# First norm of the next tile between the SSD output products, x2 rows kept on chip, two output banks in the first scan

### Which function is being tuned?

```python
def encoder_layer(x, c, ...):
    sh1, sc1, gt1, sh2, sc2, gt2 = jnp.split(mod, 6, axis=-1)
    u = rms_norm(x, g_pre_mix) * (1 + sc1) + sh1            # the first norm
    proj = u @ w_in
    z, xbc, dt_raw, p, gates = jnp.split(proj, [SPLIT_Z, SPLIT_XBC, SPLIT_DT, SPLIT_POOL], axis=-1)
...
    y, h_final = ssd_chunked(xs, dt, a, bm, cm, h0g)        # the scan
...
    y_ssd = (yg.reshape(b, L, D_INNER) * g_ssd_norm.astype(f32)).astype(x.dtype) @ w_ssd_out
...
    mix = (gate_ssd * y_ssd + gate_pool * y_pool) @ w_o
    x = x + gt1 * rms_norm(mix, g_post_mix)                 # the x2 rows
    v = rms_norm(x, g_pre_mlp) * (1 + sc2) + sh2
    hdn = jnp.square(jax.nn.relu(v @ w_up))
    x = x + gt2 * rms_norm(hdn @ w_down, g_post_mlp)        # the finished rows
```

### What was edited?

The first norm of tile t+1 moves into the output products of tile t: its statistics come after the gates on ScalarE, scaling and eviction between the gatings on VectorE, the transposes after the pool products 1, 2, 4 and 5. The x2 rows are no longer written to memory and read again for the final addition: they stay in their buffer, the MLP result is added there, and the finished rows are stored; the transfer queue's order is rewritten for it. In the first scan the outputs alternate between banks 2 and 6, and the ring of banks for other products has two instead of three. Two casts of w_o weights in the first tile are issued after columns 1 and 3 instead of 3 and 5.

```diff
...
@@ -310,9 +309,6 @@
         r = t.row0 + t.offs[j]
         return yp_d[r:r + t.subs[j], :]
 
-    def x2_rows(t, j):
-        return x2_scr[t.row0 + t.offs[j]:t.row0 + t.offs[j] + t.subs[j], :]
-
     def steps():
 
         for it in range(-1, NT):
@@ -394,13 +390,12 @@
         return pre, [(rest[cut[2 * i]:cut[2 * i + 1]], rest[cut[2 * i + 1]:cut[2 * i + 2]]) for i in range(K)]
 
 
-    xseq = [("n", tiles[T], j) for T in range(min(2, NT)) for j in range(len(tiles[T].subs))]
+    xseq = [("n", tiles[0], j) for j in range(len(tiles[0].subs))]
     for t, t1, t2 in steps():
         if t is not None:
+            if t1 is not None:
+                xseq += [("n", t1, j) for j in range(len(t1.subs))]
             xseq += [("r", t, j) for j in range(len(t.subs))]
-            if t2 is not None:
-                xseq += [("n", t2, j) for j in range(len(t2.subs))]
-            xseq += [("f", t, j) for j in range(len(t.subs))]
     xidx = {(k_, t_.ti, j_): n for n, (k_, t_, j_) in enumerate(xseq)}
 
     def xb(kind, t, j):
@@ -432,15 +427,17 @@
 
         return s_t if n == 3 else s_sq
 
-    def n1_at(t, t2, i, phase):
-
-        m = i - (21 if t is None else 0)
-        return m // 3 if t2 is not None and m >= 0 and m % 3 == phase and m // 3 < len(t2.subs) else None
+    def y_bank(t, k):
+
+        return 2 if t is None and k % 2 else 6
 
     def head_at(t, i):
 
         return HEAD[(i - 2) // 3] if t is None and i >= 2 and (i - 2) % 3 == 0 and (i - 2) // 3 < len(HEAD) else None
 
+    N1T_AT = {1: 0, 2: 1, 4: 2, 5: 3}
+    N1_SCALE_AT = {0: 0, 1: 1, 2: 2, 3: 3}
+    N1_EVICT_AT = {2: 0, 3: 1, 5: 2, 6: 3}
     n_gat0 = fresh[("gat", 0)]
     n_so = fresh[("so", 0)]
     n_mlp = fresh[("up", 0)]
@@ -553,7 +550,7 @@
             for cc in cols:
                 feature(t, "gat", gb, W, cc, ("ge", t.ti, 4 * gb + cc))
 
-        def gates_and_output(t):
+        def gates_and_output(t, t1):
             T, TT = t.ti, t.n
             s = T == 0
             late = halves_late(t)
@@ -599,6 +596,8 @@
                     b = bank_for(("pl", T, dc), ("mB", T, dc))
                     product(b[:, 0:TT], [(wpool[:, gi * 2 + kc, (dc % 2) * 128:(dc % 2 + 1) * 128], pmT[gi * 2 + kc][:, 0:TT])
                                          for kc in range(2)]).then_inc(S["pl"], mark("pl", T, dc))
+                    if t1 is not None and dc in N1T_AT:
+                        norm_transposes(t1, N1T_AT[dc], "n1t", "xn1")
                 if s:
                     pe.wait_ge(S["yge"], at("yge", "S", 0, 1))
                     s_features(("s_so", cb), (), W, 16, 2, s_ygv, sb_so, 2 * cb)
@@ -751,7 +750,7 @@
 
         def scan_and_mlp(t, t1, t2):
             pre, slots = slots_of(t, t1)
-            banks(4 if t is not None else 3, 0)
+            banks(4 if t is not None else 2, 0)
             for u in pre[:2]:
                 unit(t, u)
             for q in groups(t1) if t1 is not None else []:
@@ -805,7 +804,7 @@
                 pe.wait_ge(S["Mg"], at("Mg", T, k))
                 if q is not smp:
                     pe.wait_ge(S["tte"], at("tte", T, 3, (len(t1.subs) - 1) // 2))
-                b = bank_at(6, ("y", T, k), ("ybf", T, k))
+                b = bank_at(y_bank(t, k), ("y", T, k), ("ybf", T, k))
                 e.matmul(b[0:nt, 0:256], lhsT=ident_b[0:nt, 0:nt], rhs=xg[0:nt, 1, :], start=True, stop=False)
                 for hh in range(4):
                     e.matmul(b[0:nt, hh * 64:(hh + 1) * 64], lhsT=Mg[0:nt, hh, 0:nt], rhs=q.xs[0:nt, j, g * 256 + hh * 64:g * 256 + (hh + 1) * 64],
@@ -830,9 +829,6 @@
                     y_transposes(q, j, half, bank_at(3 if t is None else 7, ("ygt", q.ti, j, half), ("yge", q.ti, j, half)))
                 for u in slots[i][0]:
                     unit(t, u)
-                nj_ = n1_at(t, t2, i, 2)
-                if nj_ is not None:
-                    norm_transposes(t2, nj_, "n1t", "xn1")
                 if i >= 1:
                     outputs(i - 1)
                 blk = head_at(t, i)
...
@@ -977,6 +973,8 @@
                 for gb in (2, 3):
                     gate_evict(t, gb)
                     s_gate_evict(gb)
+            for j in range(len(t1.subs)) if t1 is not None else ():
+                norm_stats(t1, j, 1)
             for j, nt in enumerate(t.subs):
                 act.wait_ge(S["ssa"], had("ssa", T - 1, tiles[T - 1].lj))
                 for ob in range(2):
...
...
@@ -1438,6 +1433,11 @@
                 dve.wait_ge(S["ge"], at("ge", T, 8 + dc))
                 e.scalar_tensor_tensor(out=Er[1][:, 0:TT], in0=bank[bk("pl", T, dc)][:, 0:TT], scalar=colp[:, C_PSC + dc:C_PSC + dc + 1],
                                        in1=gT[8 + dc][:, 0:TT], op0=ALU.mult, op1=ALU.mult).then_inc(S["mB"], mark("mB", T, dc))
+                if t1 is not None:
+                    if dc in N1_EVICT_AT:
+                        norm1_evict(t1, N1_EVICT_AT[dc])
+                    if dc in N1_SCALE_AT:
+                        norm_scale(t1, N1_SCALE_AT[dc], "xn1")
             for j, nt in enumerate(t.subs):
                 dve.wait_ge(S["sq"], at("sq", "o", T, j, 1))
                 dve.wait_ge(S["lnr"], had("lnr", "o", T - 1, tiles[T - 1].lj))
@@ -1641,7 +1641,7 @@
             def results(k):
                 q, j, g = t1.items[k]
                 n_ = q.subs[j]
-                b = bank[6]
+                b = bank[y_bank(t, k)]
                 hv = lambda a: a.rearrange("p (h d) -> p h d", d=HD)
                 dve.wait_ge(S["y"], at("y", T, k))
                 dve.wait_ge(S["ybf"], at("ybf", T, k - 1) if k else had("ybf", T - 1, lk0))
@@ -1689,15 +1689,6 @@
                 if i <= K:
                     for u in slots[i][0]:
                         unit(t, u)
-                    nj_ = n1_at(t, t2, i, 1)
-                    if nj_ is not None:
-                        norm_scale(t2, nj_, "xn1")
-                    nj_ = n1_at(t, t2, i, 2)
-                    if nj_ is not None:
-                        if t is None:
-                            for p in range(2):
-                                dve.wait_ge(S[f"gst{p}"], 32)
-                        norm1_evict(t2, nj_)
                     for u in slots[i][1]:
                         unit(t, u)
             if t is not None:
...
@@ -1814,8 +1805,8 @@
                 if T == 0 and dc == 0:
                     pool.wait_ge(S["sht1"], 16)
                 e.tensor_tensor(out=VT[:, dc, 0:TT], in0=Er[0][:, 0:TT], in1=Er[1][:, 0:TT], op=ALU.add).then_inc(S["mix"], mark("mix", T, dc))
-                if T == 0 and dc in (3, 5):
-                    cast_in(n_so + 4 + (dc - 3) // 2)
+                if T == 0 and dc in (1, 3):
+                    cast_in(n_so + 4 + dc // 2)
             for j, nt in enumerate(t.subs):
                 row = xb("r", t, j)
                 pool.wait_ge(S["res1"], at("res1", T, j, 1))
@@ -1824,9 +1815,10 @@
 
         def finish_rows(t, j):
             T, nt = t.ti, t.subs[j]
-            row = xb("f", t, j)
+            row = xb("r", t, j)
             pool.wait_ge(S["fm0"], at("fm0", T, j))
-            x_loaded(pool, "f", t, j)
+            pool.wait_ge(S["x2"], at("x2", T, j))
+            pool.wait_ge(S["xn2"], at("xn2", T, j))
             e.tensor_tensor(out=row[0:nt, 0:512], in0=row[0:nt, 0:512], in1=dn0[j][0:nt, :], op=ALU.add)
             e.tensor_tensor(out=row[0:nt, 512:1024], in0=row[0:nt, 512:1024], in1=ftail[j][0:nt, :], op=ALU.add).then_inc(
                 S["fin"], mark("fin", T, j))
@@ -1934,11 +1926,10 @@
             if n in stored or kind == "n":
                 return
             slot, nt = n % NX, t.subs[j]
-            sp.wait_ge(S["x2" if kind == "r" else "fin"], at("x2" if kind == "r" else "fin", t.ti, j))
+            sp.wait_ge(S["fin"], at("fin", t.ti, j))
             n_st[slot] += 1
             stored[n] = 16 * n_st[slot]
-            dst = x2_rows(t, j) if kind == "r" else y_rows(t, j)
-            e.dma_start(out=dst, in_=xbuf[slot][0:nt, :]).then_inc(S[f"xst{slot}"], 16)
+            e.dma_start(out=y_rows(t, j), in_=xbuf[slot][0:nt, :]).then_inc(S[f"xst{slot}"], 16)
 
         def x_upto(kind, t, j):
 
@@ -1957,16 +1948,7 @@
                     else:
                         store(n - NX)
                         sp.wait_ge(S[f"xst{n % NX}"], stored[n - NX])
-                        if pk == "r":
-                            sp.wait_ge(S["xn2"], at("xn2", pt_.ti, pj))
-                if kd == "f":
-                    m = xidx[("r", tt.ti, jj)]
-                    store(m)
-                    sp.wait_ge(S[f"xst{m % NX}"], stored[m])
-                    src = x2_rows(tt, jj)
-                else:
-                    src = x_rows(tt, jj)
-                e.dma_start(out=xbuf[n % NX][0:nt, :], in_=src).then_inc(S[f"xl{n % NX}"], 16)
+                e.dma_start(out=xbuf[n % NX][0:nt, :], in_=x_rows(tt, jj)).then_inc(S[f"xl{n % NX}"], 16)
 
         def gate_row_in(r):
 
@@ -1989,23 +1971,34 @@
```

(57 more changed lines are left out.)

### What did one profiled run look like?

One profiled execution on the slowest core, in us unless ns is written; L12 is line 12 of the kernel. 1 busy time (PEld: TensorE's weight loads), 2 busy tenths in 40 slices (PEclk: granted clock), 3 DMA queues, 4 the chain that ended last, 5 costly groups with the idle time before them and its releaser, 6 DMA issues.

```text
span 3057.9 us, 58969 instructions; the slowest of 8 cores (3046.7 to 3057.9 us)
## 1 busy us (share of the span) xinstructions
PE 2754.4 (90%) x17500; PEld 1419.2 (46%) x17810; DVE 1778.6 (58%) x3836; ACT 1487.5 (49%) x4060; POOL 1157.7 (38%) x1570
## 2 busy tenths in 40 slices
PE   3967779999999999999999999999999999998977
PEld 2434434555445544455445544455445544454433
DVE  4645628674387537775387536775387636764231
ACT  2545516654266534665266534665266534664231
POOL 1036631354504562155503562154503562154501
PEclk9976689999999999999999999999999999999989
DMA  9987485796553355433553345433553354343534
GB/s 194 229 158 150 111 200 179 175 213 174 195 187 132 130 185 186 151 121 125 194 185 132 132 163 202 146 132 117 197 190 132 132 165 180 119 155 135 186 135 142
DMA packets 83285, 494.23 MB, mean 162 GB/s; under 512 B 10256, under 2 KB 10768, under 8 KB 34960
## 3 DMA queue, kind: packets, MB, share of 16 engines
q1 hardware_dynamic: 75312, 435.32, 41.7%
q0 software_dynamic: 7664, 55.12, 11.4%
HBM read 466.59 MB, written 79.45 MB: 179 GB/s over the span
## 4 chain that ended last, share of the span: by engine, by line
PE 60%; DVE 12%; DMA 11%; issue 10%; ACT 5%; POOL 1%; SPq 0%; DVEq 0%; ACTq 0%; POOLq 0%
PE psf L498 36%; PE psf L737 13%; DMA yp<-s_xb 2%; DMA wb_xbc<-s_wsl 2%; DMA s_wsl<-wb_gat 2%; DMA s_wsl<-w_xbc 2%; PE psf L790 1%; DVE s_HD L1468 1%; PE psf L788 1%; DMA s_wsl<-w_ada 1%; PE psf L649 1%; DVE s_VT L1264 1%; DMA s_wsl<-wb_so 1%; DVE s_xn L1248 1%; DVE s_bc L1479 1%
## 5 line engine op out<-in xcount | busy, mean ns | idle before, releaser
L498 PE MATMUL psf<-s_uT,s_wsl 128*128 128x512 bf16 x3493 | 798.8, 385 | 78.9 <-DVE s_bc L1481 28.1
L498 PEld LDWEIGHTS psf<-s_uT,s_wsl 128*128 128x128 bf16 x3584 | 349.2, 99 | 507.5 <-issue 117.4
L498 PE MATMUL psf<-s_VT,s_wsl 128*128 128x512 bf16 x1964 | 466.1, 380 | 7.2 <-DVE s_VT L1264 2.8
L737 PE MATMUL psf<-s_wsl,s_HD 128*128 128x512 bf16 x1977 | 468.4, 380 | 3.9 <-issue 0.9
L1185 ACT ACTIVATE s_E<-psf,s_da 128x128 f32<-128x128 f32 x1024 | 291.9, 368 | 228.4 <-PE psf L790 225.7
L1851 POOL TENSOR_TENSOR s_xg<-s_xs_all,s_wts 128x256 bf16<-128x256 bf16 x256 | 162.3, 634 | 611.5 <-DVE s_wts L1624 611.1
L1873 POOL TENSOR_TENSOR s_zs_all<-s_ybf,s_zs_all 128x256 bf16<-128x256 bf16 x256 | 176.8, 691 | 504.3 <-DVE s_ybf L1657 504.1
L1638 DVE TENSOR_TENSOR s_Mg<-s_E,psf 128x512 bf16<-128x512 f32 (+1 forms) x264 | 176.5, 668 | 253.0 <-ACT s_E L1185 251.2
L498 PEld LDWEIGHTS psf<-s_VT,s_wsl 128*128 128x128 bf16 x2048 | 194.3, 98 | 201.3 <-issue 7.5
L737 PEld LDWEIGHTS psf<-s_wsl,s_HD 128*128 128x128 bf16 x2048 | 196.1, 98 | 196.1 <-issue 2.4
L1017 ACT ACTIVATE s_HD<-psf,s_colp 128x512 f32<-128x512 f32 x256 | 195.5, 783 | 182.8 <-PE psf L498 137.3
(11 more groups left out here) (277 smaller groups left out, 4309.4 us busy)
## 6 DMA issues: line engine op xcount, KB each, us to landing
s_wsl<-wb_xbc SPq DMA_DIRECT2D x56, 1024.0 KB, 5.6
s_wsl<-wb_up SPq DMA_DIRECT2D x56, 1024.0 KB, 4.8
s_wsl<-wb_dn SPq DMA_DIRECT2D x56, 1024.0 KB, 4.9
s_xb<-xp SPq DMA_DIRECT2D x64, 512.0 KB, 4.5
s_wsl<-wb_z SPq DMA_DIRECT2D x28, 1024.0 KB, 5.5
s_wsl<-wb_gat SPq DMA_DIRECT2D x28, 1024.0 KB, 6.2
s_wsl<-wb_so SPq DMA_DIRECT2D x28, 1024.0 KB, 7.7
x_scr<-s_xb SPq DMA_DIRECT2D x32, 512.0 KB, 6.9
```

The lines of the kernel that those rows point to most:

```text
L498: inst = e.matmul(out, lhsT=l, rhs=r, start=(i == 0), stop=(i == n - 1))
L737: inst = e.matmul(bank[j][0:nt, 0:512], lhsT=HD_[:, fc, o:o + nt], rhs=state["W"][:, kk, :], start=(fc == 0), stop=(fc == 31))
```

### How fast was the old version?

| | before |
|---|---|
| median of 3 runs | 3068.4 us (3063.2 to 3471.37) |
| the profiled execution: time, span | 3058.95 us, 3057.9 us |
| PE (TensorE) busy | 2754.4 us (90%) |
| DVE (VectorE) busy | 1778.6 us (58%) |
| ACT (ScalarE) busy | 1487.5 us (49%) |
| POOL (GpSimd) busy | 1157.7 us (38%) |
| HBM read and written | 466.59 MB, 79.45 MB |
| first norm, scaling on DVE (128x1024), each | 1099 ns |
| first norm, eviction on DVE (8 operations 128x128), each operation | 332 ns |

### Faster or slower?

Faster: a run takes 0.61% less time than it did.

The kernel after takes 0.9939 times as long as the kernel before (95% interval 0.9923 to 0.9955): 18.7 us less of 3068.45 us, or about 3049.7 us by the ratio. The ratio rests on two executions of the kernel after, which took 3047.42 and 3049.39 us. Executions in which one die showed a visibly lower granted clock than the other are left out of every comparison here; for that reason the plain median of the six executions after (3343.78 us) is not used.

A forecast was written before the change was run, and what follows sets the result against it. TensorE was taken to bound the steady state and latency the first scan. Gains of 8 + 9 + 6 + 3 + 7 + 4 = 37 us, less 5 for returning waits, gave 3036 us, range 3015 to 3060.

The forecast's parts named there:

- What bounds the kernel: Whole kernel: TensorE sets the time in steady state; the first scan is bound by latency, 105.52 of 153.00 us busy.
- 15 us had been counted: Output products: the norm's scalings and evictions, about 15 us of VectorE, fit in the 18 us it is idle.
- The norm out of the first scan: First scan: 9 us gained for the norm with its transposes and the VectorE work between scan steps.
- The second output bank: First scan: a second bank gains 8 us of TensorE's 14.8 us of waits for the single output bank.
- The discount for the next wait behind the bank: First scan: state bank, mask and yz waits follow closely, so only 8 of the 14.8 us count.
- The norm out of the steady scans: Steady scans: six norm waits, 6.0 us together, go, and perhaps 3 us of other VectorE waits; transposes only move.
- The wait for the first w_o weights: First w_wo weights: the 10.8 us wait shrinks by about 7 us, the cast being issued two output columns earlier.
- Four row loads out of the start: Start, where transfers are saturated: four row loads leave, gaining 4 us.
- The x2 rows, no longer stored and read back: x2 rows: their stores and reloads were hidden, so removing them gains 0 us.
- The waits for the gate weights (wb_gat) "stay": Gates: TensorE's waits for wb_gat, 18.4 us, stay as they were.
- The way it could have been slower: Transfer queue, waiting for finished rows and the norm: TensorE waits 5 us in each of seven tiles beyond gains, giving 3070 us.
- 5 us for waits that return elsewhere: Whole kernel, place not named: 5 us taken back from the 37 us of gains for waits that return elsewhere.

### Why was the prediction right, and where it missed?

The prediction was 3036 us with a range of 3015 to 3060 us, and no change beyond 2%. The time came to about 3049.7 us (0.9939 of 3068.45 us), 18.7 us gained where 32 us had been forecast. The direction and the range held; the term for losses did not. Among the gains, misses both ways partly cancelled: too much was counted for the second bank, the w_wo weights and the row loads, too little for the steady scans, and nothing for the gates.

**What bounds the kernel.** It said that TensorE sets the time in steady state and that the first scan is bound by latency. This holds: every microsecond of TensorE work moved into the output products showed up there (186.5 to 197.2 us over six tiles, 1.8 us each for 32 transposes), while about 10.7 us more of VectorE work in them (15 us had been counted, from single durations) made them no longer than that.

**The norm out of the first scan, 9 us forecast.** With the norm moved and the outputs in one bank the first scan took 158.2 us in place of 166.6 us: 8.4 us.

**The second output bank, 8 us of the 14.8 us of waits forecast.** Alone in the old kernel it shortened the scan by 4.4 us; taken out of the new one it lengthened it by 5.1 us. The discount for the next wait behind the bank was right in kind and too small: in the old kernel, waits for the masked scores, the exponentials, the rows to be transposed and the norm took up 10.8 of the 14.8 us.

**The norm out of the steady scans, 9 us forecast with the transposes only moved.** The scans of tiles 1 to 6 lost 23.3 us and the output products gained 10.7 us, net 12.6 us. That it is the norm's leaving is shown by elimination: the six scans kept their 886.6 us with one output bank in the first scan and with the x2 traffic put back, and took 910.1 us in the old kernel with the two banks alone (909.9 us without). The scan of tile 7, which never held a norm, stayed at 144.3 to 144.5 us.

**The wait for the first w_o weights, 7 us forecast from their earlier cast.** It fell from 10.8 to 9.0 us. The first cast was issued 50.3 us after the end of the first scan in place of 59.9 us, but the transfer engines had no room: the two casts took 16.8 and 17.1 us to land before and 21.1 to 24.6 us after, and the stretch ahead of the products had a DMA share of 1.00 both times. The earlier issue bought almost nothing here.

**Four row loads out of the start, 4 us forecast.** The start, up to the end of the first projections, went from 193.9 to 193.0 us, less than the cores differ among themselves.

**The x2 rows, no longer stored and read back, 0 us forecast.** With their memory traffic put back (50.3 MB more) the ratio was 0.9943 in place of 0.9939 and the steady scans did not move. This held.

**The waits for the gate weights (wb_gat) "stay".** They came to 16.9 us in 7 waits in place of 18.4 us in 14, and the gates of six tiles took 5.5 us less (293.3 to 287.8 us). With the x2 traffic put back the gates took 289.8 us, so some 2 of the 5.5 us go with that traffic; which of the reordered transfers brought the rest was not tried.

**The way it could have been slower: 5 us of waits in each of seven tiles, from the transfer queue's new order.** This did not come. From 400 to 2880 us TensorE's only wait for weights that was not there before is one of 1.2 us.

**"5 us for waits that return elsewhere": the term that failed.** The loss was 14.5 us, in the w_o products and projections of tiles 2 to 7, and most of it has one cause that no wait before pointed to. The four transpose groups of the norm take four banks of the ring of eight, so everything behind them lands four banks further. The first channel product then asks for the bank that the last token transposes have just filled, and TensorE waits 1.2 to 2.1 us for ScalarE's eviction in each of seven projection stages on the slowest core (14.1 us together), in place of 0.9 to 1.1 us for an input of the scan from VectorE (s_da) in the same seven. In tiles 3 to 7 the wait costs 0.8 us net each, and in 31 of 40 cases (five tiles, eight cores) TensorE's clock then falls to its lower level: in tile 3 of the slowest core fifteen products take 5.08 us instead of 3.40 us. At their end, from the dt products (the small products that give the scan its step sizes) to the start of the scan, each of the six stages had taken 5.53 us, 33.2 us together; now they took 43.8 us. With the ring set back by four banks, from tile 1 on and nothing else changed, the waits of tiles 2 to 7 went, the end of each of these stages had its old 5.53 us again on all eight cores, the time at the lower clock between the start of tile 2's scan and the end of tile 7's went from 32.4 back to the 15.4 us of before, these w_o products and projections took 10.3 us less, and the ratio was 0.9912 in place of 0.9939 (the intervals overlap). The kernel waits for a whole bank to be read out, not for the bytes that it writes. The Trainium skill, "PSUM — Partial Sum Buffer", section "PSUM bank collisions raise a hardware error ⚠️", gives that as a rule: guard PSUM by bank and quadrant, or more simply by bank, not by address. No run here tried anything narrower.

The main cause of the measured outcome: taking the first norm out of the scans brought 8.4 us in the first scan and 12.6 us net in six steady tiles, the second bank 4 to 5 us, shorter gates 5.5 us; the shifted ring of banks gave back some 10 of the 14.5 us that the w_o products and projections lost. The other 4.2 us are unexplained; they lie ahead of the dt products, where setting the ring back changed nothing.

### What carries over to other kernels?

Where results pass through a ring of banks, anything that takes banks in a new place moves every later user: count the ring modulo its length at the next tight spot, and look at who last filled the bank wanted there. A wait shown in the profile is no measure of what its removal brings: in the stage bound by latency the neighbouring waits took about 10 of 14.8 us, while a wait of 2.14 us after which the clock fell had cost its stage 2.5 us although 1.1 us of it replaced another wait. Before a transfer is issued earlier, look whether the transfer engines have room at that time; here they had none, and the wait lost 1.8 us where 7 us had been counted. Removing traffic that is hidden need not gain any time: with 50.3 MB put back the ratio was 0.9943 in place of 0.9939.

### What was not expected of the hardware?

An idle stretch of 2.14 us on TensorE, ahead of fifteen dense 128x512 products, was followed by a granted clock of 0.54 over 3.7 us, and those products took 1.7 us longer. With the wait taken out the clock stayed at 1.00 there. So the lower clock cost nearly as much again as the wait. Not every such wait does it: on the same core the same wait of 2.14 us one tile later left the clock at 1.00, and over tiles 3 to 7 of the eight cores waits of 1.9 to 2.3 us were followed by the lower level in 31 of 40 cases. Before, the same stretch had a wait of 1.11 us with the clock at 1.00. The median core spent 15.4 us at the lower level over the six tiles even before, elsewhere in them.

Around two casts of 1 MB each the DMA share was 1.00 before and after. Moving the first of them 9.6 us earlier, counted from the end of the first scan, went with longer landings, from 16.8 and 17.1 us to between 21.1 and 24.6 us.
